# Two merge stages run with four PSUM banks, with the attention, compression and cached-sample stages interleaved beside them

**Profile.** How to read it: one execution, slowest core, us unless ns; L and a number is a source line. 1 busy time by engine, 2 the same in 40 slices (tenths; PEclk the granted TensorE clock), 3 DMA queues, 4 the chain that set the end, 5 groups by cost and what they waited for, 6 DMA issues and landing times. The chain is left out here.

```text
span 5322.9 us, 42261 instructions
## 1 busy us (share of the span) xinstructions
PE 4070.1 (76%) x16480; PEld 3081.5 (58%) x16480; DVE 2695.0 (51%) x3937; ACT 375.1 (7%) x881; POOL 1300.6 (24%) x790
## 2 busy tenths in 40 slices
PE   7789987999988879855669478978111399999962
PEld 6778864888877767744567467767111344444420
DVE  1120133211017966655536763661999866665567
ACT  1010000100001000001200010001000100000000
POOL 0000000000000334331135732530265322222246
PEclk9899977999998969876659776989555699999986
DMA  4434442343545989883369986993597789999999
GB/s 144 149 119 144 129 127 62 103 150 127 174 138 191 334 294 387 333 328 125 145 252 360 411 342 274 364 387 103 208 367 293 319 360 419 403 407 420 420 418 375
DMA packets 386137, 1411.42 MB, mean 265 GB/s; under 512 B 41906, under 2 KB 94626, under 8 KB 264098
## 3 DMA queue, kind: packets, MB, share of 16 engines
q0 software_dynamic: 113184, 824.23, 38.3%
q1 hardware_dynamic: 239362, 561.30, 29.4%
q10 hardware_dynamic: 33392, 23.19, 1.4%
HBM read 1381.10 MB, written 31.70 MB: 265 GB/s over the span
## 5 line engine op out<-in xcount | busy, mean ns | idle before, releaser
L2053 POOL DMA_INDIRECT ring<-in_peer_u,eid x256 | 476.3, 1861 | 2534.3 <-DVE gate L2139 1692.6
L1898 PE MATMUL m_psg<-hT,W 128*128 128x256 f32 (+1 forms) x3072 | 691.0, 388 | 28.1 <-DVEq L154 19.0
L2058 DVE SCALAR_TENSOR_TENSOR ring<-ring,h 128x2048 f32<-128x2048 f32 x256 | 578.4, 2287 | 212.6 <-DMA ring<-in_peer_u,ex_eid 211.9
L1898 PEld LDWEIGHTS m_psg<-hT,W 128*128 128x128 f32 x3072 | 591.1, 193 | 125.3 <-DVEq L154 21.2
L2058 DVE SCALAR_TENSOR_TENSOR ring<-ring,hx 128x2048 f32<-128x2048 f32 x256 | 578.2, 2288 | 102.0 <-DMA ring<-in_peer_u,eid 73.9
L2053 POOL DMA_INDIRECT ring<-in_peer_u,ex_eid x256 | 386.1, 1508 | 822.5 <-DVE ring L2058 561.5
L2063 DVE SCALAR_TENSOR_TENSOR ex_s<-ring,ex_dots,ex_s 128x2048 f32<-128x2048 f32 x128 | 301.0, 2352 | 163.0 <-DMA ring<-in_peer_v,ex_eid 156.5
L2319 PE MATMUL ex_ps<-ex_right,ex_left 128*128 128x128 f32 x512 | 105.3, 370 | 351.2 <-DVE ex_left L2423 350.9
L470 PE MATMUL pr_ps<-hT,W 128*128 128x256 f32 (+1 forms) x1536 | 342.7, 386 | 3.9 <-DVEq L154 3.9
L2063 DVE SCALAR_TENSOR_TENSOR hx<-ring,dots,hx 128x2048 f32<-128x2048 f32 x128 | 300.8, 2350 | 65.4 <-DMA ring<-in_peer_v,eid 59.0
L470 PEld LDWEIGHTS pr_ps<-hT,W 128*128 128x128 f32 x1536 | 294.8, 192 | 50.3 <-DVEq L154 4.2
(11 more groups left out here) (516 smaller groups left out, 5426.3 us busy)
## 6 DMA issues: line engine op xcount, KB each, us to landing
W<-in_w_in SPq DMA_DIRECT2D x200, 1024.0 KB, 5.3
W<-in_w_branch SPq DMA_DIRECT2D x48, 1024.0 KB, 9.3
W<-in_w_out SPq DMA_DIRECT2D x32, 1024.0 KB, 5.1
ex_v<-in_peer_v SPq DMA_DIRECT2D x32, 1024.0 KB, 10.7
hx<-in_peer_v SPq DMA_DIRECT2D x32, 1024.0 KB, 9.5
qT<-in_peer_v SPq DMA_DIRECT2D x32, 1024.0 KB, 9.1
h<-in_peer_v SPq DMA_DIRECT2D x32, 1024.0 KB, 9.5
W<-in_w_mem_kv SPq DMA_DIRECT2D x16, 1024.0 KB, 5.1
```

Source lines behind the costliest of these rows:

```text
L1898: last = nc.tensor.matmul(out[:, b, 0:C], n.W.slot(unit)[:, k, b * P:(b + 1) * P], rows[:, k0 + k, 0:C], start=(first and k == 0), stop=(f ...
L2053: nc.gpsimd.indirect_dma_start(pick.row, None, table, bass.IndirectOffsetOnAxis(ids, 0)).then_inc(pick.landed[0], 16)
L2058: nc.vector.scalar_tensor_tensor(pick.row, pick.row, 1.0, h, ALU.mult, ALU.mult, accum_out=out).then_inc(pick.used[0], 1)
```

**Starting point.**

| what | us |
|---|---|
| TensorE matmul busy | 4070.1 (76%) |
| VectorE busy | 2695.0 (51%) |
| ScalarE busy | 375.1 (7%) |
| GpSimd busy | 1300.6 (24%) |
| DMA | 1411.42 MB, mean 265 GB/s |
| group 0, first matmul of merge 0, then of the branch gates | 400.9, 569.4 |
| group 0, first matmul of the key rows, then of selected attention | 744.2, 903.9 |
| group 1, first matmul of the key rows, then of selected attention | 2336.9, 2478.8 |
| group 1, cached samples in selected attention, first and last matmul | 2569.3, 2767.3 |
| group 1, merge 1, first and last matmul | 2768.3, 2953.9 |
| group 1, projection pm, then memory stages, first matmul | 3022.7, 3097.8 |
| group 1, merge 2, first matmul | 3292.8 |
| group 1, output projection, first matmul | 3491.0 |

**Task.**

```python
h = rms_norm(x, p['norm_attn'])
(rq, rk, rv, rg, nq, kc, vc, ks, vs, kw, vw, ng, mq, mg) = split_in(h @ p['w_in'])
o_ret, ret_state = retention_branch(rq, rk, rv, rg, pos, ret_state0, p['ret_gn'])
# selected attention: compressed blocks (32 tokens each, w: 32x128x128), the top 4 blocks of 64, a window of 256
o_nsa = nsa_branch(qn, pos, kc, vc, ks, vs, wk, wv, wpos, gates, p)
o_mem = mem_attend(qm, mem_k, mem_v).reshape(B, T, MEM_W)          # 4 heads of 256, 256 memory tokens
branches = jnp.stack([o_ret, o_nsa, o_mem], axis=2)
up = jnp.einsum('btcw,cwd->btcd', branches, p['w_branch'])         # 3 x (1024 -> 2048)
gate = jax.nn.sigmoid(mg.reshape(B, T, N_BRANCH, D_MODEL))         # from h @ w_in, 3 x 2048 columns
x = x + jnp.einsum('btcd,btcd->btd', gate, up) @ p['w_out']
# experts: product keys pick 8 x 16 of 16384 rows of u and v for each token
act = gelu(jnp.einsum('nd,nhkd->nhk', hb, u[eid]))
x = x + jnp.einsum('nhk,nhkd->nd', g * act, v[eid])
```

**Patch.** Every program of a section becomes a generator that yields times, in units of one weight unit of a merge. A section can have others `beside` it: `interleave` merges the instruction order of the merge and of the sections beside it by these times, separately on each engine. Sections beside each other still follow one another strictly (`beside_arrived`). The merge takes four PSUM banks instead of eight (gate and up share them; ScalarE also copies the up product to SBUF), and the stages beside it are cut to four banks. The memory projection moves ahead of merge 0, whose company is memory attention and the cached memory; the merge of the memory branch (2) has key rows, compression, block choice, selected attention and the cached samples beside it; merge 1 comes last. The gelu stands between merges 2 and 1. The steps of the background stream are given anew (`pace`): 3 for each unit in merge 0, 4 in merge 2, 13 for each six units in merge 1, none in the stages beside. Attention adds the block choice by broadcast and the causal diagonal in an add of its own. Smaller hunks, which only add a time to yield in the other stages, are left out.

```diff
+        nc._lane.take(section)
+
+
+class Lane:
+
+
+    def __init__(self, nc, section, lengths, gap):
+        self.nc, self.section, self.lengths, self.gap, self.at = nc, section, iter(lengths), gap, 0.0
+
+    def take(self, section):
+        section.start, section.length = self.at, next(self.lengths)
+        self.at += section.length + self.gap
+        self.section.beside.append(section)
+        self.nc._beside_count += 1
+        section.number = self.nc._beside_count
+
+
+@contextmanager
+def beside(nc, section, lengths, gap=0.5):
+
+    nc._lane = Lane(nc, section, lengths, gap)
+    yield
+    nc._lane = None
+
+
+def own_steps(section, program, engine):
+
+    made = program(engine) if program else None
+    if made is not None:
+        for t in made:
+            yield section.start + section.length * t
+
+
+def beside_steps(sections, program_of, engine, n):
+
+    for k, section in enumerate(sections):
+        yield section.start
+        if k:
+            engine.wait_ge(n.beside_arrived, 4 * (section.number - 1))
+        yield from own_steps(section, program_of(section), engine)
+        yield section.start + section.length
+        engine.drain().then_inc(n.beside_arrived, 1)
+
+
+def interleave(main, other):
+
+    at_main, at_other = next(main, None), next(other, None)
+    while at_main is not None or at_other is not None:
+        if at_other is None or (at_main is not None and at_main <= at_other):
+            at_main = next(main, None)
+        else:
+            at_other = next(other, None)
+
+
+def run_section(section, program_of, engine, n):
+    section.start, section.length = 0.0, 1.0
+    interleave(own_steps(section, program_of(section), engine), beside_steps(section.beside, program_of, engine, n))
 
...
-                if section.on_tensor:
-                    section.on_tensor(pe)
+                run_section(section, lambda part: part.on_tensor, pe, n)
...
+    def fill_steps(self, sp, stream):
+
+        units, load = self.streams[stream]
+        for j in range(SLOTS_W, units):
+            yield j - SLOTS_W + 0.75
+            load(sp, j)
+        yield units
...
         mx, rs = sb("mx", [P, 2, 2]), sb("rs", [P, 2, 3])
         pcg = sb("pcg", [P, 2, NCMP])
         pt = sb("pt", [P, 2, 8, P])
-        ps_s, ps_w, ps_t, ps_o = pb("pss"), pb("psw"), pb("pst"), pb("pso")
+        ps_t, ps_so = pb("pst"), pb("pss")
+        ps_s, ps_w, ps_o = ps_so[:, 0, :], ps_so[:, 1, 0:384], ps_t[:, 1, 0:P]
         scored, biased, exped, weighted, turned, pt_saved, summed, out_saved = (
...
                 h, t = steps[i]
                 g, qt = h // HG, Z[:, h, t * P:(t + 1) * P]
-                if i >= 2:
-                    pe.wait_ge(biased, i - 1)
-                nc.tensor.matmul(ps_s[:, i % 2, 0:nsel(i)], qt, n.KS[:, g, 0:nsel(i)], start=True, stop=True)
+                if i:
+                    pe.wait_ge(biased, i)
+                nc.tensor.matmul(ps_s[:, 0:nsel(i)], qt, n.KS[:, g, 0:nsel(i)], start=True, stop=True)
                 w0, w1 = wtiles(i)[0] * P, nsel(i)
-                nc.tensor.matmul(ps_w[:, i % 2, 0:w1 - w0], qt, n.KW[:, g, w0:w1], start=True, stop=True).then_inc(scored, 1)
+                nc.tensor.matmul(ps_w[:, 0:w1 - w0], qt, n.KW[:, g, w0:w1], start=True, stop=True).then_inc(scored, 1)
 
...
                 dve.wait_ge(scored, i + 1)
                 if i >= 2:
                     dve.wait_ge(turned, i - 1)
-                nc.vector.tensor_tensor(sc[:, s, 0:nsel(i)], ps_s[:, s, 0:nsel(i)], bias[:, h // HG * G.nt + t, 0:nsel(i)], ALU.add)
-                nc.vector.tensor_tensor(sc[:, s, 512:512 + w], ps_w[:, s, 0:w], part["win"][:, 384 - w:384], ALU.add)
+                nb = nsel(i) // 64
+                nc.vector.tensor_tensor(sc[:, s, 0:nsel(i)].rearrange("p (b k) -> p b k", k=64),
+                                        ps_s[:, 0:nsel(i)].rearrange("p (b k) -> p b k", k=64),
+                                        bias[:, h // HG * G.nt + t, 0:nb].unsqueeze(2).to_broadcast([P, nb, 64]), ALU.add)
+                nc.vector.tensor_tensor(sc[:, s, 512:512 + w], ps_w[:, 0:w], part["win"][:, 384 - w:384], ALU.add)
+                dve.drain()
+                own = sc[:, s, nsel(i) - P:nsel(i)]
+                nc.vector.tensor_tensor(own, own, part["diagonal"], ALU.add)
                 dve.drain()
                 nc.vector.tensor_reduce(mx[:, s, 0:1], sc[:, s, 0:nsel(i)], AX.X, ALU.max, negate=True)
...
+            def turn(i):
+                b, part = i // PARTS, i % PARTS
+                if part == 0:
+                    pe.wait_ge(loaded[b % SLOTS], 16 * loads * (b // SLOTS + 1))
+                if i >= 2:
+                    pe.wait_ge(copied, i - 1)
+                for u in range(mine):
+                    c = (part * mine + u) * P
+                    for pg in range(npg):
+                        at = (u * npg + pg) * P
+                        last = nc.tensor.transpose(ps_t[:, i % 2, at:at + P], keys[:, b % SLOTS, pg, c:c + P], n.ident)
+                last.then_inc(turned, 1)
+
+            def score(i):
+                b, part = i // PARTS, i % PARTS
+                pe.wait_ge(copied, i + 1)
+                for u in range(mine // dblocks):
+                    col = (b * units + part * (mine // dblocks) + u) * per
+                    for pg in range(npg):
+                        for d in range(dblocks):
+                            last = nc.tensor.matmul(ps_s[:, pg, col:col + per], kt[:, i % 2, u * dblocks + d, pg * P:(pg + 1) * P],
+                                                    q[:, d, col:col + per], start=(d == 0), stop=(d == dblocks - 1))
+                last.then_inc(scored, 1)
+
+            for i in range(steps + 1):
+                if i < steps:
+                    yield when(i, 0.0)
+                    turn(i)
+                if i:
+                    yield when(i, 0.5)
+                    score(i - 1)
 
...
-            G.bg(pace)
-            dve.wait_ge(scored, NS)
+            for i in range(pace):
+                yield i / pace
+                G.bg(1)
...
                 for k in range(2):
-                    last = nc.tensor.transpose(ps_t[:, s, k * P:(k + 1) * P], pr[:, s, k * P:(k + 1) * P], n.ident)
+                    last = nc.tensor.transpose(ps_t[:, k * P:(k + 1) * P], pr[:, s, k * P:(k + 1) * P], n.ident)
                 last.then_inc(turned, 1)
                 if i + 2 <= last_step:
                     scores(i + 2)
...
             for i in range(QUADS):
                 for kq in range(4):
-                    part(i, base + UNITS * i + kq, ps_g, hT, 4 * kq, kq == 0, kq == 3, gated, gate_done)
+                    yield from part(i, UNITS * i + kq, hT, 4 * kq, kq == 0, kq == 3, up_saved, 4 * i, gate_done)
                 for kq in range(2):
-                    part(i, base + UNITS * i + 4 + kq, ps_u, oT, 4 * kq, kq == 0, kq == 1, merged, up_done)
+                    yield from part(i, UNITS * i + 4 + kq, oT, 4 * kq, kq == 0, kq == 1, gated, 4 * i + 4, up_done)
 
         @block.scalar
         def _(act):
             for i in range(QUADS):
                 for b in range(4):
+                    yield UNITS * i + 3 + (b + 1) / 4
                     if b < 3:
                         act.wait_ge(gate_done, 3 * i + b + 1)
                     else:
                         act.wait_ge(n.W.used, base + UNITS * i + 4)
                     if i:
                         act.wait_ge(merged, 4 * i - 3 + b)
-                    nc.scalar.activation(sg[:, b, :], ps_g[:, b, 0:C], ACT.Sigmoid).then_inc(gated, 1)
+                    nc.scalar.activation(sg[:, b, :], ps[:, b, 0:C], ACT.Sigmoid).then_inc(gated, 1)
+                for b in range(4):
+                    yield UNITS * i + 5 + (b + 1) / 4
+                    if b < 3:
+                        act.wait_ge(up_done, 3 * i + b + 1)
+                    else:
+                        act.wait_ge(n.W.used, base + UNITS * (i + 1))
+                    nc.scalar.copy(su[:, b, :], ps[:, b, 0:C]).then_inc(up_saved, 1)
 
         @block.vector
         def _(dve):
-            for i in range(QUADS):
-                G.bg(pace[0])
-                for b in range(4):
-                    j = 4 * i + b
-                    dve.wait_ge(gated, j + 1)
-                    if b < 3:
-                        dve.wait_ge(up_done, 3 * i + b + 1)
-                    else:
-                        dve.wait_ge(n.W.used, base + UNITS * (i + 1))
-                    if c == 0:
-                        nc.vector.tensor_tensor(mT[:, j, :], sg[:, b, :], ps_u[:, b, 0:C], ALU.mult).then_inc(merged, 1)
-                    else:
-                        nc.vector.tensor_tensor(sg[:, b, :], sg[:, b, :], ps_u[:, b, 0:C], ALU.mult)
-                        dve.drain()
-                        nc.vector.tensor_tensor(mT[:, j, :], mT[:, j, :], sg[:, b, :], ALU.add).then_inc(merged, 1)
-                    if b < 3:
-                        G.bg(pace[1])
```

(131 more changed lines are left out.)

214 lines of the change are left out of this document (123 added, 91 removed).

**Estimate beforehand.** TensorE was taken to bound group 0's dense stages, bytes group 1's merges, VectorE the last routing. Group 1 and the last stage gave 190 us, with group 0 280; less 60 for stalls, 5114 us, range 5010 to 5230.

**Outcome.** The edit saved 1.3% of the run time.

The changed kernel takes 5263.35 us (median of 4 runs, 5251.93 to 5265.99) against 5330.98 before: a ratio of 0.9871, 95% interval 0.9857 to 0.9884. That is 68 us faster; 217 were forecast, and the time lies above the stated range (5010 to 5230). The profiled execution has a span of 5264.2 us, 58.7 less than before.

The account below looks back on a forecast made before the run.

Parts of the forecast that it names:

- 60 were allowed for stalls: Whole kernel: 60 us taken off the 280 us saving for stalls of the fixed order on in-order engines.
- An interleaved merge takes as long as the larger of its two demands: Group 1, two interleaved merges: bytes decide, 117 MB in 315 us for the memory merge, 350 us for the selected merge.
- Group 0 saves 90 us: First group: 70 us saved on small stages beside the selected merge, 20 for memory attention beside its merge; attention still alone.
- The sampled tokens run alone for 145 us behind the second merge: Group 1: everything from the sampled queries on is numbered behind the selected merge's end, 145 us alone, without gathered rows.
- The catch-up ahead of the gelu goes: Group 1: the 77 us wait before the gelu, 67 us of it VectorE, goes, as 262 rows are dotted by then.
- 28 rows of v fall into the last stage and cost 66 us: Last stage's routing, limited by VectorE: 28 of 128 value rows fall there at 2.35 us each, 66 us of VectorE.
- The strongest way to slower: Interleaved merges: late gathered rows hold VectorE, attention and matmuls; merges run to their parts' sum, 5370 us; slower 0.07.

**Why the kernel got faster by 68 us and not by 217.**

The main cause of the outcome is a gain and a loss. Interleaving the small stages with the two merges is worth 149 us: with these stages run ahead of the merges instead, and all else as changed, the kernel took 5412.05 us against 5263.35. Against it stand the 28 expert rows of v (each a gather of one row for 128 tokens, 1 MB) that no longer fit ahead of the last stage and fall into its routing, where VectorE is busy nearly throughout: without them the kernel took 5185.33 us, 78 less, and its last stage 1599 us, as before the change. 149 - 78 = 71, and the change measured 68 us. What is left (order of the branches, four PSUM banks, slower attention, no rows in the small stages, no catch-up wait) about cancels: the kernel with the stages in sequence reached the last stage only 15 us later than the kernel before. That the parts cancel is a difference of runs; they were not tested one by one.

Two steps hold most of what is missing from the forecast: the length of the two interleaved merges of group 1, 124 us over it where 60 were allowed for stalls, and group 0, 77 us short. With 7 us more in the last stage that is 148 of the 158 us that the profiles show to be missing (58.7 gained, 217 forecast).

- *An interleaved merge takes as long as the larger of its two demands.* This step failed. For group 1 I took the bytes, 117 and 131 MB at the old merge's 371 GB/s, 315 and 350 us. The windows took 366 and 423 us while moving 116 and 121 MB, so the bytes were about right and the rate was not: 316 and 286 GB/s. There were two demands of nearly one size. Without gathered rows in them the merges took 285 and 317 us, 269 and 284 of it TensorE work. And their bytes are 288 and 301 us (an estimate) at the 402 GB/s that the first merge reached when it ran without company. The demands did not overlap fully. In the first merge TensorE stood 35.5 us for the first cached keys and 25.5 us for values, where without rows these waits were 2.8 and 3.5 us; at other times the DMA engines idled (0.70 busy from 2250 to 2375 us). In the second it waited 30.2 us for compression weights, 19.7 of which are there without rows too, and 37 us for VectorE, which was behind with gathered rows or stood at a meeting of the stages itself. With the rows the two merges are 81 and 106 us longer than without: 54 and 80 us more idle time, and 27 and 26 us more for the same matmuls, at a granted clock of 0.83 and 0.82 instead of 0.96 and 0.92. I had taken off 60 us for all stalls; the two windows alone are 124 us over the forecast.
- *Why the loads came late.* In the 36 us of the longest wait the gathers took 75% of the DMA engines and the loads 27%. The profile counts 1540 packets of gathers and 1542 of loads: equal turns, but packets of 7.3 KB against 2.4 KB (11.17 and 3.73 MB over these counts). The Trainium skill, DMA: Bandwidth & Descriptors, "Queues, rings and completion order", says that a DMA engine goes round its queues packet by packet. The trace agrees with it in these counts; in the run described next they are 1398 and 1627. With the rows held to the merge's progress, VectorE took 6 rows in this wait instead of 12, and TensorE still waited 33.2 us for the keys: its running ahead is not shown to be the reason.
- *Group 0 saves 90 us.* This step failed too: it saved 13. The matmuls were estimated well: 261 us of TensorE in the second merge with its company, against 168 + 85. But 30 us stayed idle in it, mostly waits for cached pages, and attention, which ran behind the merge, took 85 us, not the 60 of before. It took 81 us in the kernel with the stages in sequence, so interleaving isn't the reason. In its stretch TensorE is busy 73 us for 260 matmuls at a granted clock of 0.56, before 45 us for 256 at 0.86; the idle time, 15 and 16 us, is the same. So the added time is busy time at the lower clock. Why the clock stayed low is open: attention now has one bank for each kind of product, so a step can't start its scores before the last ones are read, and more work in its adds, and no run takes these apart. With the sections numbered so that attention runs inside the merge the kernel took 5232.38 us, 31 less. So the numbering withheld that part of the gain.
- *The sampled tokens run alone for 145 us behind the second merge.* Right: 148 us, at 90 GB/s and a clock of 0.51. Moving 24 rows from the merge to them shortened the merge by 31 us and lengthened them by 19; the kernel took 5247.04 us, 16 less, of which these two explain 12.
- *The catch-up ahead of the gelu goes.* Right: no row runs alone there any more.
- *28 rows of v fall into the last stage and cost 66 us.* Right in kind, a little low: the stage is 73 us longer in the profiles, and the whole 78 us by the run without them. VectorE is busy 66 us longer between pq and the first expansion matmul, as forecast; the other 7 us of the stage weren't traced.
- *The strongest way to slower: a late row holds VectorE, thereby attention and the merge, and the merges run as long as the sum of their parts.* The length didn't come. In the first interleaved merge of group 1 the parts in sequence took 180 + 248 = 428 us, interleaved 366; it lies about midway between the sum and the larger demand. The mechanism came in part: in the second merge TensorE waited 18.7 us for attention's work on VectorE, the longest time (8.9 us) behind six gathered rows.

**What to carry to other kernels.**

Before stages are laid beside each other, sum up each resource for the joint stretch, the full-clock TensorE work and the bytes at the best rate; where two sums come out near each other, expect a time well above both, here 366 us from 269 and 288. A load that an in-order engine waits for is worth issuing earlier when bulk gathers share the DMA engines; no run here tried that. And when background work is moved, count it to its end: the 28 rows displaced into the routing, which VectorE limits, made it 73 us longer, more than their own 66 us.

**What the runs showed of the hardware.**

- In the 36 us of TensorE's longest wait, gathers and loads shared the DMA engines by packets rather than by bytes: 1540 and 1542 packets, for 11.17 and 3.73 MB. Two 1 MB loads behind two weight loads took 41 us to land beside gathers. Beside none, TensorE waited 2.8 us for them.
- Merges without company but with 3 and 4 gathered rows for each unit moved 402 and 403 GB/s at a DMA share of 1.00, where the old merges with 2 rows moved 371 at 0.95. So at a share of 0.95 there was still room for 8% more bytes.
- Running the third merge on four PSUM banks instead of eight cost nothing: 168 us in group 0, as before.
- A small stage alone can lose much of the clock: attention behind the merge had a granted clock of 0.56, the stretch with attention inside the merge 0.94 (full speed being 2.4 GHz, half of it 1.2), and the same 1344 matmuls took 307 us instead of 333.
